# Merge stages: casts to high parts on ScalarE, a third of the low parts on GpSimd, six load buffers

### What does this kernel compute?

```python
        ys = jnp.stack([y_a, y_b, y_c], axis=0)
        proj = jnp.einsum('nbsc,ncd->nbsd', ys, w_branch[l])
        gates = jax.nn.sigmoid(p_gate.reshape(bsz, slen, N_BRANCH, D_MODEL))
        merged = jnp.einsum('bsnd,nbsd->bsd', gates, proj)
        out = merged @ w_out[l]
        x = x + rms_norm(out, post_norm_w[l])
```

```python
    merged = jax.nn.sigmoid(gate_f) * y_f + jax.nn.sigmoid(gate_d) * y_d
    return merged @ w_out
```

### What was edited?

The casts that make the high parts of the branch tiles and of `w_out` move from VectorE to ScalarE. The subtractions that make the low parts stay on VectorE for two tiles in three, and go to GpSimd for every third. The branch tiles are loaded and split one by one through six buffers, instead of in pairs through two buffers of two tiles; six loads are issued before the first cast, and each later one from ScalarE between two casts. In the same six buffers `w_out` is loaded, which had four of these and two of its own. The splitting of the units' weights and of the merged tokens stays on VectorE.

```diff
--- before.py
+++ after.py
@@ -1288,7 +1288,6 @@
 
 
     NB = len(branches)
-    PART = 2
     pcs = pieces(n_tok)
     NPC = len(pcs)
     n_tiles = n_tok // rows
@@ -1298,8 +1297,8 @@
         KY = sum(kts)
         y_hi = st.sb("y_hi", [P, KY, n_tok], F32R)
         y_lo = st.sb("y_lo", [P, KY, n_tok], F32R)
-        spare = st.sb("spare", [P, 2, PART, n_tok])
-        more = st.sb("more", [P, 2, D])
+        RAW = 6
+        raw = st.sb("raw", [P, RAW, n_tok])
         wb = st.sb("wb", [P, 2, max(kts), P])
         wb_hi = st.sb("wb_hi", [P, 2, max(kts), P], F32R)
         wb_lo = st.sb("wb_lo", [P, 2, max(kts), P], F32R)
@@ -1317,18 +1316,36 @@
         stg_at = KT * D
         stg_hi, stg_lo = (flat(y)[:, stg_at:stg_at + 2 * KT * rows].rearrange("p (s k r) -> p s k r", s=2, k=KT) for y in (y_hi, y_lo))
 
-        wo_raw = [spare[:, k // PART, k % PART, 0:D] for k in range(2 * PART)] + [more[:, k, :] for k in range(2)]
-        wo_raw = [wo_raw[k % len(wo_raw)] for k in range(KT)]
+        wo_raw = [raw[:, k % RAW, 0:D] for k in range(KT)]
         res = st.sb("res", [P, 2, D])
         gain = st.sb("gain", [P, D]) if post_gain is not None else None
 
         bank = st.ps("bank", [P, 8, 512])
 
-        parts = [(n, at, k) for n in range(NB) for at, k in [(sum(kts[:n]) + a, PART) for a in range(0, kts[n], PART)]]
-
-        upto = [max(i + 1 for i, q in enumerate(parts) if q[0] == n) for n in range(NB)]
-        y_ld = st.sems("y_loaded")
+        parts = [(n, k) for n in range(NB) for k in range(kts[n])]
+        upto = [sum(kts[:n + 1]) for n in range(NB)]
+
+
+        on_pool = lambda j: j % 3 == 2
+        by_pool = lambda n: n // 3
+        by_dve = lambda n: n - n // 3
+
+        def wait_split(eng, n):
+            if by_dve(n):
+                eng.wait_ge(y_split, by_dve(n))
+            if by_pool(n):
+                eng.wait_ge(y_split_pool, by_pool(n))
+
+        def wait_w_out(eng, n):
+            if on_pool(n - 1):
+                eng.wait_ge(wo_split_pool, by_pool(n))
+            else:
+                eng.wait_ge(wo_split, by_dve(n))
+
+        y_ld = st.sems("y_loaded", RAW)
         y_split = st.sem("y_split")
+        y_split_pool = st.sem("y_split_on_pool")
+        wo_split_pool = st.sem("w_out_split_on_pool")
         y_hi_rdy = st.sem("y_hi_ready")
         wb_hi_rdy = st.sem("unit_weights_high_ready")
         wb_split = st.sem("unit_weights_split")
@@ -1386,11 +1403,11 @@
 
             load_weights(KT // M - 1, UPT)
 
-            sp.wait_ge(y_split, len(parts))
+            wait_split(sp, len(parts))
             for k in range(KT):
-                if k >= KT - 2:
-
-                    sp.wait_ge(wo_split, k - (KT - 2) + 1)
+                if k >= RAW:
+
+                    wait_w_out(sp, k - RAW + 1)
                 sp.dma_start(wo_raw[k], w_out[k * P:(k + 1) * P, :]).then_inc(wo_ld[k], 16)
             with sp.Fori(0, n_tiles // 2) as i:
                 for s in range(2):
@@ -1407,7 +1424,7 @@
                 for u, (m, n) in enumerate(units):
                     s = u % 2
                     pe.wait_ge(wb_split, i * UPT + u + 3)
-                    pe.wait_ge(y_split, upto[n])
+                    wait_split(pe, upto[n])
 
                     pe.wait_ge(used, i * UPT + u + 1)
                     for c, (a, w) in enumerate(pcs):
@@ -1426,7 +1443,7 @@
                     for c in range(2):
                         for k in range(KT):
                             if c == 0:
-                                pe.wait_ge(wo_split, k + 1)
+                                wait_w_out(pe, k + 1)
                             for z, (m_, w_) in enumerate(((stg_hi, wo_hi), (stg_hi, wo_lo), (stg_lo, wo_hi))):
                                 last = pe.matmul(bank[:rows, 4 * s + c, :], m_[:, s, k, :], w_[:, k, c * 512:(c + 1) * 512],
                                                  start=(k == 0 and z == 0), stop=(k == KT - 1 and z == 2))
@@ -1436,17 +1453,31 @@
         def _(act):
             for q in stored:
                 act.sem_inc(q, 16)
-            for j, (n, at, k) in enumerate(parts):
-                if j >= 2:
-
-                    act.wait_ge(y_split, j - 1)
-                y_at = (at - k0[n]) * P
-                act.dma_start(spare[:, j % 2, 0:k, :], branches[n][1][y_at:y_at + k * P, :].rearrange("(k p) t -> p k t", p=P)).then_inc(y_ld[j % 2], 16)
+
+            def load_y(j):
+                n, k = parts[j]
+                if j >= RAW:
+
+                    wait_split(act, j - RAW + 1)
+                act.dma_start(raw[:, j % RAW, :], branches[n][1][k * P:(k + 1) * P, :]).then_inc(y_ld[j % RAW], 16)
+
+            for j in range(RAW):
+                load_y(j)
+            for j in range(KY):
+                act.wait_ge(y_ld[j % RAW], 16 * (j // RAW) + 16)
+                act.activation(y_hi[:, j, :], raw[:, j % RAW, :], ACT.Copy).then_inc(y_hi_rdy, 1)
+                if 2 <= j < KY - RAW + 2:
+                    load_y(j + RAW - 2)
             with act.Fori(0, KT // M) as i:
                 for u, (m, n) in enumerate(units):
                     s = u % 2
                     act.wait_ge(gate_ld[s], i * (8 * UPT) + 16 * (u // 2 + 1))
                     act.activation(gate[:, s, :], gate[:, s, :], ACT.Sigmoid).then_inc(sig, 1)
+
+            act.wait_ge(prod, n_units + 2)
+            for k in range(KT):
+                act.wait_ge(wo_ld[k], 16)
+                act.activation(wo_hi[:, k, :], wo_raw[k], ACT.Copy).then_inc(wo_hi_rdy, 1)
             with act.Fori(0, n_tiles // 2) as i:
                 for s in range(2):
                     if post_gain is not None:
@@ -1464,6 +1495,17 @@
 
         @block.gpsimd
         def _(pool):
+            for j in range(KY):
+                if on_pool(j):
+                    pool.wait_ge(y_ld[j % RAW], 16 * (j // RAW) + 16)
+                    pool.wait_ge(y_hi_rdy, j + 1)
+                    pool.tensor_tensor(y_lo[:, j, :], raw[:, j % RAW, :], y_hi[:, j, :].bitcast(F32), ALU.subtract).then_inc(y_split_pool, 1)
+            pool.wait_ge(prod, n_units + 2)
+            for k in range(KT):
+                if on_pool(k):
+                    pool.wait_ge(wo_ld[k], 16)
+                    pool.wait_ge(wo_hi_rdy, k + 1)
+                    pool.tensor_tensor(wo_lo[:, k, :], wo_raw[k], wo_hi[:, k, :].bitcast(F32), ALU.subtract).then_inc(wo_split_pool, 1)
             pool.wait_ge(neghalf_ld, 16)
             if post_gain is not None:
                 with pool.Fori(0, n_tiles // 2) as i:
@@ -1490,11 +1532,12 @@
                 dve.tensor_tensor(wb_lo[:, s, 0:k, :], wb[:, s, 0:k, :], wb_hi[:, s, 0:k, :].bitcast(F32), ALU.subtract).then_inc(wb_split, 1)
 
             split_unit(0, 0)
-            for n, (_, at, k) in enumerate(parts):
-                dve.wait_ge(y_ld[n % 2], 16 * (n // 2) + 16)
-                dve.tensor_copy(y_hi[:, at:at + k, :], spare[:, n % 2, 0:k, :]).then_inc(y_hi_rdy, 1)
-                dve.wait_ge(y_hi_rdy, n + 1)
-                dve.tensor_tensor(y_lo[:, at:at + k, :], spare[:, n % 2, 0:k, :], y_hi[:, at:at + k, :].bitcast(F32), ALU.subtract).then_inc(y_split, 1)
+            for j in range(KY):
+                if on_pool(j):
+                    continue
+                dve.wait_ge(y_ld[j % RAW], 16 * (j // RAW) + 16)
+                dve.wait_ge(y_hi_rdy, j + 1)
+                dve.tensor_tensor(y_lo[:, j, :], raw[:, j % RAW, :], y_hi[:, j, :].bitcast(F32), ALU.subtract).then_inc(y_split, 1)
             with dve.Fori(0, KT // M) as i:
                 c = Steps(dve, step, i * PER)
                 for u, (m, n) in enumerate(units):
@@ -1526,8 +1569,9 @@
 
             stage(0, 0)
             for k in range(KT):
+                if on_pool(k):
+                    continue
                 dve.wait_ge(wo_ld[k], 16)
-                dve.tensor_copy(wo_hi[:, k, :], wo_raw[k]).then_inc(wo_hi_rdy, 1)
                 dve.wait_ge(wo_hi_rdy, k + 1)
                 dve.tensor_tensor(wo_lo[:, k, :], wo_raw[k], wo_hi[:, k, :].bitcast(F32), ALU.subtract).then_inc(wo_split, 1)
             stage(0, 1)
```

### What does the profiler show before the change?

One profiled execution on the slowest core, in us unless ns is written; L12 is line 12 of the kernel. 1 busy time (PEld: TensorE's weight loads), 2 busy tenths in 40 slices (PEclk: granted clock), 3 DMA queues, 4 the chain that ended last, 5 costly groups with the idle time before them and its releaser, 6 DMA issues. The chain is left out here.

```text
span 4155.3 us, 80593 instructions
## 1 busy us (share of the span) xinstructions
PE 3409.6 (82%) x33164; PEld 2841.2 (68%) x33164; DVE 1595.1 (38%) x2592; ACT 996.7 (24%) x1970; POOL 372.4 (9%) x415
## 2 busy tenths in 40 slices
PE   7989988888859959989995899999769943877872
PEld 5867777788648759988885788888668641444441
DVE  3144653344345531116653355554344223111113
ACT  2022311122212021104442344454210020111211
POOL 0000000000000000000000321231100003222221
PEclk9999999999979979999997899999789956899996
DMA  3336455211344333324433111110043224999995
GB/s 102 96 98 200 140 187 180 79 49 36 120 151 145 111 95 94 95 87 157 155 128 105 59 51 37 37 48 23 12 151 114 75 88 189 416 417 409 410 411 202
DMA packets 325813, 598.34 MB, mean 144 GB/s; under 512 B 58167, under 2 KB 222944, under 8 KB 305532
## 3 DMA queue, kind: packets, MB, share of 16 engines
q1 hardware_dynamic: 275583, 465.19, 32.0%
q10 hardware_dynamic: 38436, 112.70, 7.7%
q0 software_dynamic: 11568, 17.09, 1.1%
HBM read 475.68 MB, written 140.00 MB: 148 GB/s over the span
## 5 line engine op out<-in xcount | busy, mean ns | idle before, releaser
L3126 PE MATMUL ex_bank_ps<-ex_w_gate_up_sb,ex_xT_sb 128*64 128x256 f32 x2240 | 300.3, 429 | 115.6 <-DMA ex_w_gate_up_sb<-in_w_up_e 114.0
L3126 PEld LDWEIGHTS ex_bank_ps<-ex_w_gate_up_sb,ex_xT_sb 128*64 128x64 f32 x2240 | 180.5, 155 | 244.8 <-issue 163.4
L360 PE MATMUL in_bank_ps<-in_h_hi_sb,in_w_hi_sb 128*128 128x352 f32 (+4 forms) x968 | 332.9, 344 | 10.7 <-DVE in_w_lo_sb L315 10.7
L360 PE MATMUL in_bank_ps<-in_h_lo_sb,in_w_hi_sb 128*128 128x352 f32 (+4 forms) x968 | 333.4, 344 | 0.0
L360 PE MATMUL in_bank_ps<-in_h_hi_sb,in_w_lo_sb 128*128 128x352 f32 (+4 forms) x968 | 330.5, 341 | 0.0
L1416 PE MATMUL mix_bank_ps<-mix_y_hi_sb,mix_wb_hi_sb 128*128 128x512 f32 (+2 forms) x480 | 171.4, 357 | 76.7 <-DVE mix_y_lo_sb L1497 54.5
L3210 DVE TENSOR_TENSOR ex_hidden_sb<-ex_silu_g_sb,ex_bank_ps 128x128 f32<-128x128 f32 x70 | 20.2, 288 | 485.4 <-ACT ex_silu_g_sb L3173 466.8
L360 PEld LDWEIGHTS in_bank_ps<-in_h_hi_sb,in_w_hi_sb 128*128 128x128 f32 (+1 forms) x968 | 181.1, 187 | 25.9 <-issue 11.4
L432 PE MATMUL qkv_tile_bank_ps<-in_h_hi_sb,qkv_tile_w_hi_sb 128*128 128x352 f32 (+1 forms) x576 | 188.1, 327 | 12.1 <-DVE qkv_tile_w_lo_sb L419 12.1
L360 PEld LDWEIGHTS in_bank_ps<-in_h_hi_sb,in_w_lo_sb 128*128 128x128 f32 (+1 forms) x968 | 181.2, 187 | 13.7
L360 PEld LDWEIGHTS in_bank_ps<-in_h_lo_sb,in_w_hi_sb 128*128 128x128 f32 (+1 forms) x968 | 181.2, 187 | 13.1
(11 more groups left out here) (448 smaller groups left out, 7732.3 us busy)
## 6 DMA issues: line engine op xcount, KB each, us to landing
ex_w_gate_up_sb<-in_w_gate_e SPq DMA_DIRECT2D x70, 1024.0 KB
ex_w_gate_up_sb<-in_w_up_e SPq DMA_DIRECT2D x70, 1024.0 KB
ex_w_down_sb<-in_w_down_e SPq DMA_DIRECT2D x70, 1024.0 KB
in_w_sb<-in_w_in SPq DMA_DIRECT2D x45, 512.0 KB
scr_p2T<-in_o_sb ACTq DMA_DIRECT2D x28, 520.0 KB
qkv_x_sb<-scr_p2T SPq DMA_DIRECT2D x8, 1560.0 KB
scr_p2T<-qkv_tile_o_sb ACTq DMA_DIRECT2D x24, 520.0 KB, 3.0
prep_tile_w_sb<-in_w_in SPq DMA_DIRECT2D x24, 512.0 KB
```

What stands on the lines that cost most here:

```text
L360: last = pe.matmul(bank[:width, 4 * s + n, 0:m], w_[:, s, k, 0:width], h_[:, k, a:a + m], start=(k == 0 and z == 0), stop=(k == KT - 1 and ...
L3126: last = t.matmul(bank[m * BT:(m + 1) * BT, GU_B + b % 2, 0:2 * P], xT[:, s, k, at:at + BT], wgu[:, ws, :, k, m * P:(m + 1) * P], start=(k ...
```

### How long did it take before?

| what | value |
|---|---|
| median of three runs | 4153.21 us |
| the profiled execution: its time | 4157.1 us |
| the profiled execution: its span | 4155.3 us |
| TensorE matmul busy | 3409.6 us (82%) |
| VectorE busy | 1595.1 us (38%) |
| ScalarE busy | 996.7 us (24%) |
| GpSimd busy | 372.4 us (9%) |
| granted TensorE clock, mean | 0.905 of full speed |
| HBM traffic, mean | 148 GB/s over the span |
| merge stage of block 1, start to its `w_out` part | about 1191 to 1356 us |
| merge stage of block 2, start to its `w_out` part | about 3017 to 3188 us |

### What was expected?

The prediction saw the change act where TensorE stands idle, at both ends of the two merge stages. Gains of 9 + 7 + 2 + 14 = 32 us, taken as 30, gave 4123 us, 8 in 10 between 4112 and 4139.

### What happened to the run time?

Run time stayed within half a per cent, down by 0.38%.

The change took 4142.45 us (median of nine runs, 4129.88 to 4147.06) against 4156.02 us for the kernel before (nine runs, 4150.39 to 4159.22): ratio 0.9962 with a 95% interval of 0.9953 to 0.9972, so 12 to 20 us faster. The forecast was 4123 us.

What follows compares the result with a forecast made beforehand.

Steps and rivals of the forecast that it cites:

- The `w_out` part: End of both merge stages: eight steps fall from 1.9 to some 1.3 us and the clock rises sooner, 14 us for both.
- The second unit of block 1: Start of block 1's merge stage: loads take 27 us, so it starts near 1220 instead of 1228.9, a gain of 9 us.
- The first unit of block 1: Start of the merge stage: ScalarE casts while weights arrive late, three low parts remain, 3.7 us instead of 7.
- The second unit of block 2: Start of block 2's merge stage: it needs all tiles, the last through cast and GpSimd (2.3 us), a gain of 7 us.
- A shorter time at half clock while the units run: Merge stages: a shorter gap spares TensorE part of its time at half clock, 2 us in all.
- That the gains of both stages pass to the end: Whole kernel: both merge stages' gains pass straight to the end, as every stage waits for the one before.
- The rival, a slower kernel by late first weights and a slowed GpSimd: Merge stages: each start 3 us later, each `w_out` part 2 us: 4163 us; slower by over 0.2% had chance 0.03.

### Why was the prediction wrong?

The change made the kernel faster, 0.9962 (0.9953 to 0.9972), by less than half of what was forecast: 13.6 us by the medians (4156.02 to 4142.45 us) instead of 30 us, to 4123 us, with 4139 us as the upper bound. The main cause is that a low part on GpSimd stops VectorE's casts and subtractions for as long as GpSimd works. (A low part is the subtraction that gives the rest of a float beside its high part; GpSimd had every third.) With the third of the low parts of `w_out` put back on VectorE and nothing else altered the kernel took 4126.41 us instead of 4142.45, and the two spans from VectorE's taking of a stage's last gated product to its result for the first token tile fell from 28.72 and 24.82 us to 21.96 and 20.69 us. That is 10.9 of the 16 us; where the rest went is open.

The rule stands in the Trainium skill, "SBUF — State Buffer", section "Who interferes with whom": a VectorE instruction with two inputs in SBUF, or one that runs in a two-port mode, as a cast can, and a GpSimd instruction that reads SBUF exclude each other, and the one issued second waits for the whole of the first. The trace agrees: in the changed kernel VectorE's low parts ended 1.08 and 1.09 us after GpSimd's and took 3.25 and 3.36 us instead of 1.22, a cast ended 0.28 us after GpSimd's low part and took 2.57 us instead of 0.43.

Step by step:

- **The `w_out` part (the last part of a stage, where that matrix is split and the merged tokens are multiplied by it), forecast 14 us for both stages with "GpSimd and ScalarE stay ahead there": 1.9 us.** This is the step that failed; it is 12 of the 18 us by which the sum of 32 us exceeds the 13.95 us found in the spans. GpSimd was ahead of TensorE with its own tiles, but it started its two low parts while VectorE stood before the first token tile and the first tile of `w_out`, which TensorE needs first. VectorE lost 2.0 + 2.1 us, TensorE's first step waited 10.3 us instead of 6.1, and the buffers of the last two loads came free late, which in block 1 cost a wait of 2.08 us and about as much again at half clock. With no low part of `w_out` on GpSimd the two spans are 7.34 and 5.41 us shorter than before, 12.8 us together, close to the 14 us forecast: what was missing in the sum was the hold-up.
- **The second unit of block 1 (128 output columns of the second branch, multiplied when its weights are split), forecast 9 us earlier: 4.65 us.** That the loads hold it back was right: 27 us were estimated for them, and the windows of the changed kernel (length, busy us of PE, PEld, DVE, ACT and POOL, TensorE clock, DMA share, GB/s) show them end about 27 us after the first was issued at 1190.93:

```profile
1215.00:1217.00 2.00, 2.00 (x10) 1.63 (x9) 0.90 (x1) 1.79 (x2) 1.03 (x1) 1.00 1.01 401
1217.00:1219.00 2.00, 1.07 (x5) 0.56 (x3) 1.81 (x1) 1.38 (x3) 1.37 (x1) 1.00 0.22 88
1219.00:1221.00 2.00, 0.00 (x0) 0.00 (x0) 2.00 (x3) 1.98 (x2) 1.03 (x1) 1.00 0.01 4
```

  The forecast let the second unit start 2 us after that; it started at 1223.9. From 1217.19 on VectorE made two low parts in 3.40 us, the first of them held up, then the weights' cast, held up as well, in 2.57 us, and their low part in 0.69 us. With GpSimd out of the merge stages the second unit came 6.2 us earlier than before. The rest of the nine was too small an allowance for what follows the loads: in that kernel they ended at about 1221, VectorE's last five low parts ran from 1218.51 to 1224.40, the weights took 1.1 us more, and the second unit started at 1225.6, some 4.5 us after the loads.
- **The first unit of block 1, forecast about 3 us earlier (no term of the sum): 0.4 us.** Counted from the first tile load it began at 19.2 us, before at 19.7 us. From the cast of its weights on it took 5.3 us instead of 8.3, the 3 us forecast. But VectorE could split the weights only 13.9 us after the first tile load (1204.82 - 1190.93), before 11.3 us (1202.60 - 1191.27). Six tile loads in front of the weights instead of four are the likely reason; it wasn't isolated by a run. The wait for VectorE's first low part also held ScalarE, which issues the loads in order with its casts:

```profile
1199.28 1.06 ACT L1468 ACTIVATE mix_y_hi_sb<-mix_raw_sb 128x1024 fp32r<-128x1024 f32 x1 [2.15 <-DMA mix_raw_sb<-scr_yaT]
1207.14 0.34 ACTq L1462 DMA_DIRECT2D mix_raw_sb<-scr_ybT  x1
1207.52 1.06 ACT L1468 ACTIVATE mix_y_hi_sb<-mix_raw_sb 128x1024 fp32r<-128x1024 f32 x1 [7.19 <-DVE mix_y_lo_sb L1540]
...
1218.77 1.06 ACT L1468 ACTIVATE mix_y_hi_sb<-mix_raw_sb 128x1024 fp32r<-128x1024 f32 x1 [0.17 <-DMA mix_raw_sb<-scr_ycT]
```

  The fourth cast waited 7.19 us for VectorE's first low part. What this cost wasn't isolated; probably not much, as the DMA engines' mean share was 0.84 or more in every window of 2 us from 1193 to 1217.
- **The second unit of block 2, forecast 7 us earlier: 7.1 us.** Right in size, but partly by luck: the sum had no hold-up in it, and with GpSimd out of the merge stages it is 8.2 us.
- **A shorter time at half clock while the units run, forecast 2 us:** hardly there. The units took 0.3 us less in both blocks together.
- **That the gains of both stages pass to the end:** right. The spans of the two stages give 13.95 us, the medians 13.6 us, the ratio 15.8 us.
- **The rival, a slower kernel by late first weights and a slowed GpSimd,** was right on the weights (2.6 us later in block 1) and had the roles of the other half exchanged: GpSimd was slowed by 0.8 us at most (2.34 us alone, at most 3.12 us), VectorE by 2.1 us.

### What carries over to other kernels?

Work handed from VectorE to GpSimd was not parallel work here, where both subtract tiles in SBUF: a third of the low parts, meant to relieve VectorE, stopped it for 2 us at a time, and the worst place was where GpSimd's data were ready first and VectorE's next instruction was the one that TensorE waited for. ScalarE took the casts without disturbing VectorE: with no low part on GpSimd, VectorE's went on at 1.15 us each beside them (seven in 8.04 us). Give GpSimd such work only where VectorE is idle or off the path, and price the hold-up at up to the whole duration of GpSimd's instruction.

When a stage reuses load buffers, a hold-up at its first step comes back at its last: look at which split frees the last loads, and at what the wait does to TensorE's clock.

### What did the runs show of the hardware that was not expected?

- A low part of 128 x 1024 floats took 2.34 us on GpSimd with VectorE idle, and 1.22 us on VectorE. In the Trainium skill, "GPSIMD Engine Reference", section "3.1 Elementwise — side-by-side cycle accounting", the ratio for an addition of two inputs over 2048 elements is 1.96; here, for a subtraction, it is 1.92.
- In the changed kernel a wait of TensorE of 2.08 us in block 1, after some 4 us of work at a granted clock of 1.00, was followed by half clock: work began again at 1370.86 with matmuls of 0.39 us, and from 1371.92 on they took 0.63 us, at a granted clock of 0.50, until about 1375. With the last two tiles of `w_out` loaded early the wait was gone and the span 4.4 us shorter, twice the wait's length. Behind the wait of 1.20 us in block 2 the granted clock stayed at 1.00, and the same edit brought 1.3 us.
- The stretch between the first result of block 1 and the first load of block 2, nearly all of it outside the merge stages, took 1631.4 us before, 1632.8 us after, 1626.4 us with the low parts of `w_out` on VectorE, 1618.9 us with no work on GpSimd, 1629.9 us with the two tiles loaded early, and 1625.4 us with both. The nine runs of the changed kernel lie 17 us apart. Differences below some 10 us between single executions of a kernel this long can't be read from the end; they have to be read from the stage.
